# Moving value-transpose evictions and the old-output weighing to VectorE, and reordering VectorE's weight sums and bank exits, in dilated attention

## The edit

Five things change, all in the attention stage. The nine (or eight) transposes of the values come in one burst at `s == 0`, the ninth into the bank `qk[0]`, and VectorE instead of ScalarE copies all of them, after its projection work of that sub-step; TensorE waits for these copies before the first logits of the turn. The old output is weighed by VectorE instead of GpSimd. The merge's last step (`add_before`, with that multiplication in it) moves from `s == 4` to `s == 3`. The sums of weight blocks move one projection block later (from remainders 0, 2, 3 to 1, 3, 4). The exits of the fourth and third quarter (`s_c22`, `s_c21`) move one block earlier (to remainders 3 and 4 in all cases).

```diff
@@ -1356,7 +1356,7 @@
         late_unit = lambda j: a_in["w_bo"][j] if j < 16 else a_in["w_bo"][j - 8] if j < 24 else a_in["w_in2"][(U_SQ, U_SK)[j - 24]]
         out_of = lambda j: ((j - 8) // KT, (j - 8) % KT)
         rows_of = {18: (0,), 19: (1, 2), 20: (3,), 21: (4, 5), 22: (6,), 23: (7,)}
-        MERGE = 9
+        MERGE = 10
         by_head = lambda t: t[:, :, :].rearrange("p t (h c) -> p (t h) c", h=2)
         part = lambda i: share[:, i:i + 1, :, :].rearrange("p a t h -> p (t h) a").broadcast_to([P, 2 * tiles, 64])
         gated = [(k, None) for k in range(KT - 2)] + [(7, 0), (6, 0), (7, 1), (6, 1)]
@@ -1499,17 +1499,11 @@
             pool.dma_start(post2[:, :], a_in["post1"]).then_inc(s_meta, 16)
             pool.dma_start(meta[:, :, :], a_in["lead"][:, :, P - META:P]).then_inc(s_meta, 16)
 
-            def weigh_before(b):
-                pool.wait_ge(s_merge, MERGE * b + 7)
-                pool.wait_ge(s_before, 32 * b + 32)
-                nc.gpsimd.tensor_tensor(by_head(before), by_head(before), part(1), ALU.mult).then_inc(s_weighed, 1)
-
             def turn(n):
                 ag, ahp = divmod(n - 1, B_PAIRS)
                 bg, bhp = divmod(n - 2, B_PAIRS)
                 b = n - 2 - B_PAIRS
                 if bg >= 1:
-                    weigh_before(b)
                     pool.wait_ge(s_merge, MERGE * (b + 1))
                     for tile, rows in in_order(before, o_dram.tensor, bhp * P + bg * T * D, D, P, bg):
                         pool.dma_start(rows, tile).then_inc(s_stored, 16)
@@ -1534,7 +1528,6 @@
 
             for n in range(1, turns + 1):
                 turn(n)
-            weigh_before(2 * B_PAIRS - 1)
             pool.wait_ge(s_y, 16)
             pool.wait_ge(s_ydone, 1)
             for k in range(KT):
@@ -1648,16 +1641,6 @@
                         sums(b)
                     for blk in begun(work[n, s]):
                         block_work(blk)
-                    if s == 0:
-                        act.wait_ge(s_v8 if ag < 2 else s_vt, n)
-                        wait(act, s_pv, tiles * a)
-                        if n == 1:
-                            act.wait_ge(s_blo, 8)
-                        nc.scalar.activation(v[:, 0:4, :], tr[:, :].rearrange("p (m c) -> p m c", c=P), ACT.Copy)
-                        nc.scalar.activation(v[:, 4:8, :], pv[:, :].rearrange("p (m c) -> p m c", c=P), ACT.Copy).then_inc(s_vts, 1)
-                    if s == 1 and ag < 2:
-                        act.wait_ge(s_vt, n)
-                        nc.scalar.activation(v[:, tiles, :], tr[:, 0:P], ACT.Copy).then_inc(s_v9, 1)
                     if 3 <= s < 3 + tiles:
                         t = s - 3
                         c = tiles * a + t
@@ -1827,18 +1810,16 @@
                 for s in range(SUB):
                     for x in work[n, s][0:1 if s == 0 else None]:
                         gemm(x)
-                    if s == 1 and ag < 2:
-                        pe.wait_ge(s_vts, n)
-                        nc.tensor.transpose(tr[:, 0:P], v_new[a % 2][:, tiles * P:tiles * P + P], ident).then_inc(s_vt, 1)
                     if s == 0:
                         values_ready(pe, a)
                         wait(pe, s_pt, tiles * a)
                         wait(pe, s_o, tiles * a)
-                        off = 0 if ag < 2 else WINDOW
-                        for m in range(tiles):
-                            last = nc.tensor.transpose((tr, pv)[m // 4][:, (m % 4) * P:(m % 4) * P + P],
-                                                       v_new[a % 2][:, off + m * P:off + m * P + P], ident)
-                        last.then_inc(s_v8 if ag < 2 else s_vt, 1)
+                        wait(pe, s_max, tiles * a)
+                        off, cnt = (0, tiles + 1) if ag < 2 else (WINDOW, tiles)
+                        for m in range(cnt):
+                            dst = (tr, pv, qk[0])[m // 4]
+                            last = nc.tensor.transpose(dst[:, (m % 4) * P:(m % 4) * P + P], v_new[a % 2][:, off + m * P:off + m * P + P], ident)
+                        last.then_inc(s_vt, 1)
                         for x in work[n, s][1:]:
                             gemm(x)
                     if 1 <= s < 1 + tiles:
@@ -1846,6 +1827,7 @@
                         c = tiles * a + t
                         if t == 0:
                             attention_ready(pe, a)
+                            pe.wait_ge(s_vts, n)
                         wait(pe, s_max, c)
                         k0 = t * P + (WINDOW if ag == 2 else 0)
                         for hh in range(2):
@@ -1857,9 +1839,7 @@
                         t = s - 3
                         c = tiles * a + t
                         pe.wait_ge(s_exp, c + 1)
-                        if t == 0:
-                            pe.wait_ge(s_vts, n)
-                            wait(pe, s_v9, min(n, 2 * B_PAIRS))
+                        pe.wait_ge(s_vts, n)
                         wait(pe, s_pt, c)
                         for hh in range(2):
                             for x in range(wd // P):
@@ -2024,18 +2005,17 @@
                     seven.split_lo(dve, n + 3)
                 j, r = divmod(n + 4, Seven.N)
                 if j < NP:
-                    if r == (0 if j else 1):
+                    if r == 1:
                         seven.add_lower(dve, j)
                         seven.add_left(dve, j)
-                    if r == 2:
+                    if r == 3:
                         seven.add_three(dve, j)
-                    if r == 3:
+                    if r == 4:
                         seven.add_four(dve, j)
                 j, r = divmod(n - 1, Seven.N)
                 if n < 1:
                     return
                 second = 1.0 if pairs[j][0] != "v" else -1.0
-                behind = 1 if j < NP - 1 else 0
                 if r == 3:
                     dve.wait_ge(s_xc, j + 1)
                     dve.wait_ge(seven.multiplied, n)
@@ -2043,7 +2023,6 @@
                     dve.wait_ge(s_zc, j + 1)
                     dve.wait_ge(s_n2, j + 1)
                     nc.vector.tensor_tensor(n3, n3, n2, ALU.add).then_inc(s_n3, 1)
-                if r == 3 + behind:
                     free_to_leave(dve, j, 1)
                     dve.wait_ge(s_n3, j + 1)
                     out, view = dest(j, 1, 1)
@@ -2051,7 +2030,7 @@
                         nc.vector.tensor_tensor(out, view(bv[:, :]), view(n3), ALU.add).then_inc(s_c22, 1)
                     else:
                         nc.vector.scalar_tensor_tensor(out, view(bv[:, :]), -1.0, view(n3), ALU.mult, ALU.subtract).then_inc(s_c22, 1)
-                if r == 4 + behind:
+                if r == 4:
                     dve.wait_ge(seven.multiplied, n)
                     out, view = dest(j, 1, 0)
                     if second > 0:
@@ -2105,8 +2084,9 @@
             def add_before(b, bhp):
                 dve.wait_ge(s_lns, b + 1)
                 nc.vector.tensor_tensor(lse_new[:, :, 2 * bhp:2 * bhp + 2], top[:, :, :], lns[:, :, :], ALU.add)
-                dve.wait_ge(s_weighed, b + 1)
-                link(nc.vector.tensor_tensor(before[:, :, :], before[:, :, :], o[:, :, :], ALU.add), b, 8)
+                dve.wait_ge(s_before, 32 * b + 32)
+                link(nc.vector.tensor_tensor(by_head(before), by_head(before), part(1), ALU.mult), b, 8)
+                link(nc.vector.tensor_tensor(before[:, :, :], before[:, :, :], o[:, :, :], ALU.add), b, 9)
 
             def turn(n):
                 a, b = n - 1, n - 2 - B_PAIRS
@@ -2116,6 +2096,14 @@
                 for s in range(SUB):
                     for blk in begun(work[n, s]):
                         block_work(blk)
+                    if s == 0:
+                        dve.wait_ge(s_vt, n)
+                        wait(dve, s_pv, tiles * a)
+                        nc.vector.tensor_copy(v[:, 0:4, :], tr[:, :].rearrange("p (m c) -> p m c", c=P))
+                        last = nc.vector.tensor_copy(v[:, 4:8, :], pv[:, :].rearrange("p (m c) -> p m c", c=P))
+                        if ag < 2:
+                            last = nc.vector.tensor_copy(v[:, 8, :], qk[0][:, 0:P])
+                        last.then_inc(s_vts, 1)
                     if 1 <= s < 1 + tiles:
                         t = s - 1
                         c = tiles * a + t
@@ -2132,8 +2120,8 @@
                                 scale=1.0, scalar=3e38, op0=ALU.add, op1=ALU.min,
                                 accum_out=pair_max[:, t, hh:hh + 1])
                         last.then_inc(s_max, 1)
-                    if b >= 0 and s in (1, 2, 4):
-                        {1: weigh, 2: own, 4: add_before}[s](b, bhp)
+                    if b >= 0 and 1 <= s < 4:
+                        (weigh, own, add_before)[s - 1](b, bhp)
                     if 4 <= s < 4 + tiles:
                         t = s - 4
                         c = tiles * a + t
...
```

(4 more changed lines are left out.)

## What the kernel has to compute

```python
for gi, (window, dil) in enumerate(B_GROUPS):
    # logits = q k^T * dh**-0.5 + bias, masked to the window; m = max, den = sum
    # o = softmax(logits) @ v ; lse = m + log(den)
    o, lse = dilated_window_group(q[gi], k[gi], v[gi], table[gi], dil, window // (2 * dil))
wts = jax.nn.softmax(jnp.stack(lses), axis=0)
o = jnp.einsum('gbsh,gbshd->bshd', wts, jnp.stack(outs))
y = (o.reshape(bsz, s, B_WIDTH) * jax.nn.silu(gate)) @ w_out
```

## Baseline

| what | value |
|---|---|
| time, median of 3 runs | 3672.75 us (3670.88 to 3679.53) |
| time of the profiled execution | 3670.88 us |
| its span | 3669.1 us |
| granted TensorE clock, mean | 0.978 |
| TensorE (PE) busy | 3492.2 us, 95% |
| VectorE (DVE) busy | 2121.6 us, 58% |
| ScalarE (ACT) busy | 1493.1 us, 41% |
| GpSimd (POOL) busy | 153.7 us, 4% |

### Profiler output for the unedited kernel

How to read it: one execution, slowest core, us unless ns; L and a number is a source line. 1 busy time by engine, 2 the same in 40 slices (tenths; PEclk the granted TensorE clock), 3 DMA queues, 4 the chain that set the end, 5 groups by cost and what they waited for, 6 DMA issues and landing times. The chain is left out here.

```text
span 3669.1 us, 47801 instructions
## 1 busy us (share of the span) xinstructions
PE 3492.2 (95%) x17578; PEld 2821.1 (77%) x17578; DVE 2121.6 (58%) x4144; ACT 1493.1 (41%) x2956; POOL 153.7 (4%) x167
## 2 busy tenths in 40 slices
PE   8999999989999999999999899999879999999999
PEld 6878887767777777777777687778867877878887
DVE  5477773575555666666676635545666566654443
ACT  4254453344444444444444434444323333232222
POOL 0000001000000011111110200000000000000000
PEclk9999999999999999999999999999979999999999
DMA  4232225521221112122233300111323222222233
GB/s 144 96 106 87 101 87 188 174 70 58 61 61 59 59 61 67 60 64 60 65 94 114 132 31 31 45 61 64 106 82 104 100 85 71 97 102 94 96 98 121
DMA packets 162583, 316.83 MB, mean 86 GB/s; under 512 B 33744, under 2 KB 79360, under 8 KB 162224
## 3 DMA queue, kind: packets, MB, share of 16 engines
q1 hardware_dynamic: 144432, 268.49, 22.2%
q0 software_dynamic: 15808, 36.89, 3.2%
q10 hardware_dynamic: 2112, 8.39, 0.6%
HBM read 260.22 MB, written 59.71 MB: 87 GB/s over the span
## 5 line engine op out<-in xcount | busy, mean ns | idle before, releaser
L142 DVE TENSOR_TENSOR all_w_lo<-all_w_raw,all_w_hi 128x1024 fp32r<-128x1024 f32 x241 | 295.1, 1225 | 257.6 <-ACT all_w_hi L137 257.6
L137 ACT ACTIVATE all_w_hi<-all_w_raw 128x1024 fp32r<-128x1024 f32 x241 | 253.5, 1053 | 456.0 <-PE om_z L155 262.6
L1675 ACT ACTIVATE at_p<-at_logit,da_pair_max 128x256 f32<-128x256 f32 (+1 forms) x384 | 177.9, 465 | 230.6 <-DVE da_pair_max L2130 230.6
L155 PE MATMUL om_z<-all_hi,all_w_hi 128*128 128x512 f32 x640 | 256.7, 401 | 7.8 <-DVE all_w_lo L142 4.6
L155 PE MATMUL om_z<-all_hi,all_w_lo 128*128 128x512 f32 x640 | 255.0, 398 | 0.0
L155 PE MATMUL om_z<-all_lo,all_w_hi 128*128 128x512 f32 x640 | 253.4, 396 | 0.0
L155 PE MATMUL pr_g<-all_hi,all_w_hi 128*128 128x344 f32 (+1 forms) x624 | 212.5, 341 | 11.5 <-PEq L45 5.0
L155 PE MATMUL om_z<-om_h_hi,all_w_hi 128*128 128x512 f32 x512 | 202.7, 396 | 1.7 <-DVE all_w_lo L142 1.7
L155 PE MATMUL pr_g<-all_hi,all_w_lo 128*128 128x344 f32 (+1 forms) x624 | 204.2, 327 | 0.0
L155 PE MATMUL pr_g<-all_lo,all_w_hi 128*128 128x344 f32 (+1 forms) x624 | 203.3, 326 | 0.0
L155 PE MATMUL om_z<-om_h_lo,all_w_hi 128*128 128x512 f32 x512 | 200.6, 392 | 0.0
(11 more groups left out here) (817 smaller groups left out, 8792.9 us busy)
## 6 DMA issues: line engine op xcount, KB each, us to landing
all_w_raw<-in_w_mlp SPq DMA_DIRECT2D x128, 512.0 KB, 3.4
all_w_raw<-in_w_qkv SPq DMA_DIRECT2D x136, 256.0 KB, 2.7
all_w_raw<-in_w_ug SPq DMA_DIRECT2D x48, 512.0 KB, 4.1
all_w_raw<-in_w_in SPq DMA_DIRECT2D x27, 512.0 KB, 3.5
all_w_raw<-in_w_v SPq DMA_DIRECT2D x20, 512.0 KB, 4.6
vhat<-ag_vst ACTq DMA_DIRECT2D x4, 2048.0 KB, 7.3
ow_v<-vhat SPq DMA_DIRECT2D x16, 512.0 KB, 3.3
da_before<-o_groups POOLq DMA_DIRECT2D x32, 256.0 KB, 3.5
```

What stands on the lines that cost most here:

```text
L137: self.nc.scalar.activation(self.hi[b][:, :], self.raw[b][:, :], ACT.Copy).then_inc(self.hi_done[b], 1)
L142: self.nc.vector.tensor_tensor(self.lo[b][:, :], self.raw[b][:, :], self.hi[b][:, :].bitcast(F32), ALU.subtract).then_inc(self.lo_done[b], 1)
L155: last = self.nc.tensor.matmul(out, wp[b][:, w], ap[:, k, cols], start=(k == 0 and m == 0), stop=(k == KT - 1 and m == 2))
L1675: last = nc.scalar.activation(p[t % 2][:, hh, 0:wd], logit[t % 2][:, hh, 0:wd], ACT.Exp, scale=-1.0, bias=pair_max[:, t, hh:hh + 1], accum ...
```

## Timing with the edit

The kernel now needs 0.94% more time.

The changed kernel takes 3707.94 us (median of 4 runs, 3701.5 to 3712.64) against 3671.82 us before: the ratio is 1.0094, with a 95% interval of 1.0074 to 1.0114. It is slower by about 36 us. The profiled execution has a span of 3706.6 us, 37.5 us longer than before.

A forecast was written before the change was run, and what follows sets the result against it. The prediction took TensorE to bound the attention stage, busy 97.10 of 100 us. About 35 us of new waits less some 12 us of old ones, net about 23 us slower, gave 3696 us, between 3673 and 3722 us.

The forecast's parts named there:

- the new waits of TensorE: Attention stage, 8 merging turns of each kind: TensorE waits about 2 us for copies or maximum; about 35 us with after-effects.
- the old waits that vanish: Attention stage: some 12 us of TensorE's 20.7 us for the row maximum go, as weight sums leave the sub-steps delaying it.
- half a microsecond of after-effects: Attention stage, merging turns: added to each wait of about 2 us, less for the first group; counted within the 35 us.

## Afterwards

### Why the prediction was right in direction and range, and where it missed

It foresaw 3696 us, 24 us slower, within 3673 to 3722 us; measured were 36 us more.

**Main cause.** The change puts six VectorE operations (a lower part, two weight sums, two sums of banks, one exit, about 4.5 us) into one block of every projection, where three stood before, and puts behind this packed block the value copies (in the even turns) or the next row maximum (in the odd turns). TensorE waits for both: between 900 and 2000 us 20.4 us in 11 waits for the copies, and 18.7 us in 11 waits for the maximum. Undoing only the new order of sums and exits takes the whole loss away (ratio to the kernel before 1.0001 instead of 1.0094). In the kernel before, that order alone gives 1.0063 (the earlier exits alone 1.0045, the later sums alone 0.9994), the copies alone 1.0001. Putting only the weight sums back in the changed kernel leaves 1.0017. And the loss of the profiled execution has two parts: 14.2 us more idle time of TensorE, and 23.3 us more for the same 17578 matmuls, most of it because the clock falls to 1.2 GHz behind the longer waits.

**Right: the new waits of TensorE come from the packed block.** The prediction said that in every second turn the copies end about 6 us after the transposes and TensorE waits nearly 2 us; the trace shows 5.8 us and waits of 1.6 to 2.3 us. It said 1.9 us for the maximum in the other merging turns; the trace shows 1.8 to 2.3 us.

**Wrong in its reason and its size: the old waits that vanish.** The prediction took off 12 us of the old waits for the maximum, because the weight sums leave the sub-steps in which they delayed it. Of the 20.9 us after, 18.7 us are new: they stand behind the packed block of the odd turns (11 waits of 0.93 to 2.34 us). So of the 20.7 us before, some 18.5 us had gone. The sums are not the main reason: moving them alone, in the kernel before, left 17.2 us. The longest of the old waits, seven of 1.37 to 1.44 us, ended behind a multiplication of the merge, a lower part and an exit, with no weight sum among them. In the even turns TensorE already stands still for the copies: with these given back to ScalarE, ten waits for the maximum, 11.9 us, are there again.

**Mis-sized: what a wait leaves behind it.** The prediction put half a microsecond of after-effects on a wait (8 us for 16 waits), without a cause. The cause that the runs showed is the clock, and it took 20.5 us. Between 900 and 1960 us the kernel before has waits for VectorE of up to 1.4 us, and no window of 4 us with a granted clock below 0.95; the changed kernel has 18 waits of 1.6 to 2.3 us and 12 such falls, with 1.7 us lost in the one that was looked at closely. Added over the attention stage, the clock cost 10.2 us before and 30.7 us after. With idle multiplications in these waits, and VectorE unchanged, the falls went from 12 to 1, the clock cost 10.2 us again, and TensorE's own work took 18.2 us less. The Trainium skill, page "TensorE: Matmul & The Clock Gate", section "HAM oscillation — how this bites in real kernels", describes a kernel whose matmuls restart at the half rate after every wait between two groups. The trace here agrees in the half rate, with 0.50 granted behind a wait of 1.93 us; but the waits of that kernel are longer, and here 6 of the 18 had no fall.

**The sum.** Waits and after-effects together were to make 23 us. The idle time grew by 14.2 us, less than that, and the slower matmuls added 23.3 us: two misses with opposite signs, so that the forecast came this near partly by luck. Read as half a microsecond behind each of 16 waits of about 2 us, its terms make 40 us of new waits rather than the 35 it added up.

**Fallen: that the copies and the packed block cost only together.** This was the first theory after the result. The order of sums and exits alone cost 0.63%. What holds of it is that the copies cost only behind the packed block: with the order and the merge of the change in place, the copies on VectorE make 0.94% out of 0.32%; without the new order they cost nothing.

**Open.** With the waits filled, the profiled execution gained 18.3 us, the timed runs about a third of the loss. The mean granted clocks of all executions narrow down how much of the 36 us is the clock: 0.972 in the changed kernel (6 executions), 0.975 with the waits filled (4), 0.977 in the kernel before beside these (25). The span times one less the clock gives 103.8, 91.4 and 85.6 us. By this estimate the clock is about 18 us of the loss, and the fills gave back 12 us of it. Which share of the 0.45% that the earlier exits alone cost comes from a wait of VectorE, 16.5 us in all, for the ninth transpose was not taken apart.

### What to carry to other kernels

An engine with a mean load of 62% can hold up a full one: look at what stands in its queue, in order, ahead of the result that is waited for, and count the time from when the first of it can start. A move that is free in one order (the weight sums: 0.9994) can cost 0.77% in another, so parts of a change must be priced in place. And neither the sum of TensorE's waits nor the longest of them tells what they do to the clock: 20.7 us in 33 waits for the maximum of up to 1.4 us left it alone, 25.9 us in 39 such waits of up to 1.4 us (the earlier exits alone) brought 3 falls, and so did 17.2 us in 14 waits of up to 2.0 us (the later sums alone), in a kernel that was no slower. So read the granted clock behind the waits, and price the whole.

### What the runs showed of the hardware

The falls of the clock behind waits of 1.6 to 2.3 us, in an engine that is otherwise 95% busy, had not been expected. Not every such wait has one, and length alone does not decide it: in the changed kernel a wait of 1.61 us that ended at 1045.03 us, one of 2.31 us (1444.59 us) and one of 2.34 us (1877.32 us) were followed by a granted clock of 1.00. With the earlier exits alone, falls came behind a single wait of 1.43 us (1350.79 us), and behind two waits of 1.00 and 0.98 us (1603.20 and 1605.04 us); in the kernel before, waits of 1.44 us had none.

A second one: with GpSimd's multiplication of 1.90 us in the kernel before, the operation of VectorE beside it took twice its time, 1.38 us:

```profile
1481.02 1.38 DVE L1204 SCALAR_TENSOR_TENSOR all_w_lo<-all_w_raw,all_w_hi 128x512 fp32r<-128x512 f32 x1 [1.15 <-ACT all_w_hi L1196]
```

After the change, without that neighbour, the same operation of the same place in a turn takes 0.69 us:

```profile
1294.86 0.69 DVE L1204 SCALAR_TENSOR_TENSOR all_w_lo<-all_w_raw,all_w_hi 128x512 fp32r<-128x512 f32 x1 [1.15 <-ACT all_w_hi L1196]
```

The Trainium skill, page "Advanced Engine Details and Errata", section "GPSIMD Details", states that GpSimd shares a read and a write interface with VectorE and that operations with two inputs in SBUF conflict; these two rows agree. So in this place the multiplication moved to VectorE costs it 1.22 us and gives 0.69 us back.
